# The modulation product of a hybrid diffusion backbone: eight 1,024-row slices against two stationary columns, before and after they are spread over four column groups of TensorE

## What was changed

The condition's transpose `condT` becomes a tile of its own of 128 x 8 x 32, zero but for two columns. Both parts of the product now use a unit of one 128-row slice of w_ada by 2048 columns, and each unit takes four f32 matmuls of 512 columns: the q-th has the same 32 stationary columns and writes PSUM partitions 32q to 32q+31 (`ps[32 * q:32 * q + 32, 7, :]`). The first part leaves the split path: no `high`, no `low`, no `condR`. Its results lie on four partition groups, so the bias comes in six small DMAs where there were three, one DVE addition covers all, and the four-row `bcast` reads its rows from four partition groups (`mod_at`). The second part takes columns in halves of 512 of all four vectors; `row_` runs behind passes 1 and 3 alone, as one addition of 128 x 512. The DeltaNet loops of PE, DVE, ACT, POOL and the loop of loads on SP are written out, with constant semaphore values. The diff, cut to its core:

```diff
-        condT = col(2 * KC).rearrange("p (k c) -> p k c", c=2)
...
+        condT = sb("condT", [P, KC, 32])
...
-        condR = [hT[:, x].rearrange("p a b -> p (a b)")[:, 0:KC * P].rearrange("p (k m) -> p k m", k=KC) for x in range(2)]
...
-        MOD_DMAS, LAY_DMAS = 3, 12
+        MOD_DMAS, LAY_DMAS = 6, 12
...
         def sp_(u):
-            return u - U_ADB * sum(u >= a + U_ADB for a in u_adb)
+            return u - U_ADA * sum(u >= a + U_ADA for a in u_ada) - U_ADB * sum(u >= a + U_ADB for a in u_adb)
...
-        MODS = [(0, 0), (1, 0), (0, 1), (1, 1), (2, 1), (3, 1)]
+        MODS = [None, None, (0, 1), (1, 1), (2, 1), (3, 1)]
+
+        def mod_at(m, n):
+
+            return (2 * m + n, 0, 0) if m < 2 else MODS[m] + (512 * n,)
...
-                for j in range(U_ADA // 2):
-                    for h in range(2):
-                        rows(u_ada[l] + 2 * j + h, wa, 4 * h, 512 * j)
+                for k in range(U_ADA):
+                    load(u_ada[l] + k, wa[k, :, 0:2 * D])
...
-                with sp.Fori(0, 4) as i:
-                    for q in range(4):
-                        rows(u_adb[l] + q, wa, 0, i * 256 + (2 + q) * D, i, KC, 256, 4)
+                for j in range(U_ADB):
+                    n, k = j // KC, j % KC
+                    src = wa[k, :, 2 * D:6 * D].rearrange("p (q n) -> p q n", q=4)[:, :, 512 * n:512 * n + 512]
+                    load(u_adb[l] + j, src, unit(u_adb[l] + j).rearrange("p (q n) -> p q n", q=4))
...
+                for q in range(4):
+                    pool.dma_start(mod[32 * q:32 * q + 2, 0, 0:512], bc(A["b_ada"][l, 512 * q:512 * q + 512], 2)).then_inc(s_mod, 16)
+                for n in range(2):
+                    q = mod_at(1, n)[0]
+                    pool.dma_start(ngr[32 * q:32 * q + 2, 0, 0:512], bc(A["norm_g"][l, GAIN[1], 512 * n:512 * n + 512], 2)).then_inc(s_mod, 16)
...
-                cT = condT.rearrange("p k (o c) -> p k o c", o=1).to_broadcast([P, KC, P // 2, 2])
-                ocd.inc(AC(condR[0].rearrange("p k (o c) -> p k o c", c=2), cT, ACT.Copy), "hi")
-                for j in range(U_ADA):
-                    high(act, u_ada[l] + j)
-                    if j == 4 and l == 0:
-                        ss_(l, 0, lambda g: xt[:, g, :], x_there)
+                if l == 0:
+                    ss_(l, 0, lambda g: xt[:, g, :], x_there)
                 act.wait_ge(ada_v.sem, ada_v.at("mod", l))
-                omh.inc(AC(mod_hi[0][:, :], mod[:, 0, :], ACT.Copy), "h")
+                omh.inc(AC(mod_hi[0][:, 0:512], mod[:, 0, 0:512], ACT.Copy), "h")
...
-                with act.Fori(0, 4) as i:
+                for i in range(4):
...
-                pe.wait_ge(cnd_v.sem, cnd_v.at("lo", l))
-                for j in range(U_ADA // 2):
-                    for h in range(2):
-                        prod(u_ada[l] + 2 * j + h, 0,
-                             [(ps[:, j, :], condR[0][:, 4 * h + k], condR[1][:, 4 * h + k], k * 512, h + k == 0, h == 1 and k == 3)
-                              for k in range(4)])
+                for k in range(U_ADA):
+                    u = u_ada[l] + k
+                    wait_in(pe, u)
+                    for q in range(4):
+                        ins = mm(ps[32 * q:32 * q + 32, 7, :], condT[:, k, :], unit(u)[:, 512 * q:512 * q + 512],
+                                 start=(k == 0), stop=(k == KC - 1))
+                    ins.then_inc(unit_lo, 1)
...
-                with pe.Fori(0, 4) as i:
+                for i in range(4):
...
-                    def rest_(q):
-                        u = u_adb[l] + q
-                        wait_in(pe, u, i, 4)
-                        pe.wait_ge(adb_v.sem, adb_v.at("r%d" % (q - 2), l, i) if q > 1 else adb_v.at("r%d" % (q + 2), l, i - 1))
-                        for k in range(KC):
-                            ins = mm(ps[0:2, 6 + q % 2, 0:256], condT[:, k], unit(u)[:, 256 * k:256 * k + 256],
+                    def rest_(h):
+                        u, k = u_adb[l] + 4 * i + h, (4 * i + h) % KC
+                        wait_in(pe, u)
+                        for q in range(4):
+                            ins = mm(ps[32 * q:32 * q + 32, 6 + i // 2, :], condT[:, k, :], unit(u)[:, 512 * q:512 * q + 512],
                                      start=(k == 0), stop=(k == KC - 1))
                         ins.then_inc(unit_lo, 1)
...
-                dve.wait_ge(cnd_a.sem, cnd_a.at("hi", l))
-                cT = condT.rearrange("p k (o c) -> p k o c", o=1).to_broadcast([P, KC, P // 2, 2])
-                c0, c1 = (x.rearrange("p k (o c) -> p k o c", c=2) for x in condR)
-                own(init_v, "condT")
-                ocd.inc(TT(c1, cT, c0.bitcast(F32), ALU.subtract), "lo")
-                for b in range(U_ADA):
-                    low(dve, u_ada[l] + b)
                 ms_(l, 0)
                 dve.wait_ge(s_mod, 16 * MOD_DMAS * (l + 1))
-                for b in range(4):
-                    q, c = MODS[b // 2]
-                    wait_used(dve, u_ada[l] + 2 * b + 1)
-                    m = mod_row(q, c, b % 2)
-                    oad.inc(TT(m, ps[0:2, b, :], m, ALU.add), "row")
+                wait_lo(dve, u_ada[l] + U_ADA - 1)
+                oad.inc(TT(mod[:, 0, 0:512], ps[:, 7, :], mod[:, 0, 0:512], ALU.add), "row")
                 own(ada_v, "row", l)
-                oad.inc(STT(mod[32:34, 0, :], mod[32:34, 0, :], 1.0, ngr[32:34, 0, :], ALU.add, ALU.mult), "mod")
+                for n in range(2):
+                    q = mod_at(1, n)[0]
+                    mo = mod[32 * q:32 * q + 2, 0, 0:512]
+                    oad.inc(STT(mo, mo, 1.0, ngr[32 * q:32 * q + 2, 0, 0:512], ALU.add, ALU.mult), "mod")
 
                 def mod_low(c):
+                    n = 512 * (c + 1)
                     dve.wait_ge(mdh_a.sem, mdh_a.at("h", l, c))
-                    oml.inc(TT(mod_lo[:, c, :], mod[:, c, :], mod_hi[c][:, :].bitcast(F32), ALU.subtract), "l")
+                    oml.inc(TT(mod_lo[:, c, 0:n], mod[:, c, 0:n], mod_hi[c][:, 0:n].bitcast(F32), ALU.subtract), "l")
...
-                    def row_(q):
-                        wait_lo(dve, u_adb[l] + q, i, 4)
-                        m = mod[32 * q:32 * q + 2, 1, bass.ds(i * 256, 256)]
-                        oab.inc(TT(m, ps[0:2, 6 + q % 2, 0:256], m, ALU.add), "r%d" % q)
+                    def row_(n):
+                        wait_lo(dve, u_adb[l] + KC * n + KC - 1)
+                        m = mod[:, 1, 512 * n:512 * n + 512]
+                        oab.inc(TT(m, ps[:, 6 + n, :], m, ALU.add), "r")
...
-                        if v < 3:
-                            row_(v - 1)
...
-                    row_(2)
...
-                    row_(3)
-
-                own(adb_v, "r3", l, 3)
+                    if i % 2:
+                        row_(i // 2)
```

More of the change, by code:

```diff
@@ L170, in program, with ds @@
         dnx = sb("dnx", [P, WRING * 2 * UNIT + 2 * 2048 + 2048])
+        def ds(o, n):
+            return slice(o, o + n) if isinstance(o, int) else bass.ds(o, n)
         def cut(t, at, shape):
@@ L306, in program @@
         clr_v = steps("mod_cleared", 1, ["mod"])
-        init_v = steps("init_dve", 1, ["half", "condT"])
+        init_v = steps("init_dve", 1, ["half", "condZ", "condT"])
         lay_g = steps("layer_pool", 1, [("pads", 2)])
-        cnd_a = steps("cond_act", 1, ["hi"])
-        cnd_v = steps("cond_dve", 1, ["lo"])
-        ada_v = steps("ada_dve", 1, [("row", 4), "mod"])
-        adb_v = steps("adb_dve", 4, ["r%d" % q for q in range(4)])
+        ada_v = steps("ada_dve", 1, ["row", ("mod", 2)])
+        adb_v = steps("adb_dve", 2, ["r"])
         adm_v = steps("gains_dve", 1, [("mod", 3)])
@@ L680, in _ @@
                     pool.dma_start(ngh[32 * q:32 * q + 2, :], bc(A["norm_g"][l, GAIN[m]], 2)).then_inc(s_gain, 16)
-                with pool.Fori(0, 3) as i:
+                for i in range(3):
                     dn_masks(i)
@@ L713, in _ @@
                 act.sem_inc(s.sem, s.per)
-            (oi, ocd, orr, onr, oev, oga, ocv, onl, odn, okt, oat, oout, off, ofh, ort, omo, opr, omh) = (Order(s) for s in A_STEPS)
+            (oi, orr, onr, oev, oga, ocv, onl, odn, okt, oat, oout, off, ofh, ort, omo, opr, omh) = (Order(s) for s in A_STEPS)
             AC = act.activation
@@ L982, in bcast @@
             def bcast(bank, m, g):
-                q, c = MODS[m]
                 for n in range(2):
-                    for x, r in enumerate((mod_hi[c][32 * q:32 * q + 2, 512 * n:512 * n + 512], mod_lo[32 * q:32 * q + 2, c, 512 * n:512 * n + 512])):
+                    q, c, c0 = mod_at(m, n)
+                    for x, r in enumerate((mod_hi[c][32 * q:32 * q + 2, c0:c0 + 512], mod_lo[32 * q:32 * q + 2, c, c0:c0 + 512])):
                         ins = mm(ps[:, bank + n, :], selR[32 * q:32 * q + 2, g * P:(g + 1) * P], r, start=(x == 0), stop=(x == 1))
@@ L1170, in state @@
                             ins = mm(ps[:, b, 256 * x:256 * x + 256], kqv[s][:, 1 - x, 1],
```

(19 more changed lines are left out.)

16 lines of the change are left out of this document (5 added, 11 removed).

## What the kernel has to compute

```
mod = silu(cond) @ w_ada[l] + b_ada[l]      # cond: 2 rows (context, latent) x 1024; w_ada[l]: 1024 x 6144, f32
sh1, sc1, gt1, sh2, sc2, gt2 = split(mod, 6)
h = rmsnorm(x, gn[0]) * (1 + sc1) + sh1      # needs the first two vectors only
y = token_mixers(h)                          # one input projection (7712 columns) -> windowed attention | gated DeltaNet
x = x + gt1 * rmsnorm(y, gn[1])
h = rmsnorm(x, gn[2]) * (1 + sc2) + sh2
x = x + gt2 * rmsnorm(ffn(h), gn[3])         # layer 0: dense SwiGLU; layer 1: top-2-of-8 expert SwiGLU
```

## The kernel as it stood

| what | value |
|---|---|
| time, median of 3 runs (lowest to highest) | 2573.05 us (2571.41 to 2574.4) |
| profiled execution, first to last instruction | 2568.7 us |
| mean granted TensorE clock, share of full | 0.948 |
| PE busy | 2298.4 us (89%), 11956 instructions |
| DVE busy | 1774.8 us (69%) |
| ACT busy | 1185.7 us (46%) |
| POOL busy | 210.1 us (8%) |
| HBM traffic over the span | 537.74 MB, 209 GB/s |

### Its profile

The page is one execution under the profiler, slowest core; times in us unless marked ns, Lnnn a source line. Parts: engine busy times, 40 slices in busy tenths (PEclk is TensorE's granted clock), DMA queues, the critical chain, the costliest instruction groups (busy, mean ns, idle before and its releaser), DMA issues.

```text
span 2568.7 us, 33466 instructions
## 1 busy us (share of the span) xinstructions
PE 2298.4 (89%) x11956; PEld 1886.9 (73%) x11956; DVE 1774.8 (69%) x2153; ACT 1185.7 (46%) x1147; POOL 210.1 (8%) x267
## 2 busy tenths in 40 slices
PE   6999888788997899988868699999999998999994
PEld 5988656567997798756557587877777786878782
DVE  6576677564545677677654587888878887878783
ACT  4443111342333454311152376666666666667671
POOL 1020323100001012132210000000000000000000
PEclk8999999898998799999989699999999999999997
DMA  7445332152553554522224199999989898999891
GB/s 252 147 163 164 101 102 69 41 164 98 169 183 132 187 174 151 175 70 69 86 84 137 66 354 333 328 335 329 333 306 336 317 361 300 340 330 342 316 361 69
DMA packets 276942, 537.74 MB, mean 209 GB/s; under 512 B 9420, under 2 KB 89356, under 8 KB 276804
## 3 DMA queue, kind: packets, MB, share of 16 engines
q1 hardware_dynamic: 273124, 526.10, 58.7%
q0 software_dynamic: 3680, 9.80, 1.2%
HBM read 532.19 MB, written 3.67 MB: 209 GB/s over the span
## 4 chain that ended last, share of the span: by engine, by line
PE 70%; issue 14%; DVE 9%; DMA 3%; ACT 3%; POOL 1%; DVEq 0%; ACTq 0%; SPq 0%; POOLq 0%
PE ps L976 31%; PE ps L979 16%; PE ps L1035 6%; PE ps L1132 4%; ACT wsp L422 2%; PE ps L958 2%; DVE wsp L427 2%; DVE dnx L1656 2%; DMA ring<-in_w_e_down 1%; DMA ring<-in_w_ada 1%; PE ps L1162 1%; PE ps L1020 1%; PE ps L1332 1%; PE ps L1343 1%; PE ps L1163 1%
## 5 line engine op out<-in xcount | busy, mean ns | idle before, releaser
L427 DVE TENSOR_TENSOR wsp<-ring,wsp 128x2048 fp32r<-128x2048 f32 x469 | 1062.6, 2288 | 239.2 <-ACT wsp L422 238.0
L422 ACT ACTIVATE wsp<-ring 128x2048 fp32r<-128x2048 f32 x469 | 891.8, 1915 | 361.2 <-PE ps L979 212.0
L976 PE MATMUL ps<-wsp,hT 128*128 128x512 f32 (+1 forms) x3456 | 798.5, 380 | 64.8 <-ACT wsp L422 53.5
L976 PEld LDWEIGHTS ps<-wsp,hT 128*128 128x128 f32 x3456 | 615.6, 194 | 188.3 <-issue 40.1
L979 PE MATMUL ps<-wsp,hT 128*128 128x512 f32 (+1 forms) x1728 | 410.5, 371 | 1.9 <-DVE wsp L427 1.6
L979 PEld LDWEIGHTS ps<-wsp,hT 128*128 128x128 f32 x1728 | 303.5, 190 | 62.0 <-DVE wsp L427 7.6
L976 PE MATMUL ps<-wsp,fT 128*128 128x512 f32 x1072 | 270.6, 397 | 22.0 <-ACT wsp L422 20.6
L976 PEld LDWEIGHTS ps<-wsp,fT 128*128 128x128 f32 x1072 | 204.4, 192 | 66.3 <-issue 22.3
L979 PE MATMUL ps<-wsp,fT 128*128 128x512 f32 x536 | 142.9, 392 | 0.5 <-DVE wsp L427 0.5
L1035 PE MATMUL ps<-hT,wsp 128*128 128x256 f32 x1152 | 143.0, 287 | 0.0
L1035 PEld LDWEIGHTS ps<-hT,wsp 128*128 128x128 f32 x1152 | 142.1, 196 | 0.0
(11 more groups left out here) (268 smaller groups left out, 2066.4 us busy)
## 6 DMA issues: line engine op xcount, KB each, us to landing
ring<-in_w_e_gate SPq DMA_DIRECT2D x112, 1024.0 KB, 7.1
ring<-in_w_e_up SPq DMA_DIRECT2D x112, 1024.0 KB, 7.1
ring<-in_w_e_down SPq DMA_DIRECT2D x112, 1024.0 KB, 6.4
ring<-in_w_in SPq DMA_DIRECT2D x60, 1024.0 KB, 5.4
ring<-in_w_ada SPq DMA_DIRECT2D x48, 1024.0 KB, 5.3
ring<-in_w_ff_gate SPq DMA_DIRECT2D x11, 1024.0 KB, 5.3
ring<-in_w_ff_up SPq DMA_DIRECT2D x11, 1024.0 KB, 5.4
ring<-in_w_ff_down SPq DMA_DIRECT2D x11, 1024.0 KB, 5.6
```

Of the source, the lines that this page charges most:

```text
L422: act.activation(part(u, 0), unit(u), ACT.Copy).then_inc(unit_hi, 1)
L427: dve.tensor_tensor(part(u, 1), unit(u), part(u, 0).bitcast(F32), ALU.subtract).then_inc(unit_lo, 1)
L976: mm(o, (hi, lo)[x], part(u, 0)[:, c:c + wide], start=(first and x == 0), stop=False)
```

## A guess before measuring

PE was busiest; transfers paced the first part, a PE-DVE chain the DeltaNet loop. Gains 20.4 + 41.4 less 13.6 for the clock give 48.2 us: 2520.5 profiled, 2525 forecast; range 2512 to 2563.

## On the chip

The kernel now needs 1.5% less time.

The changed kernel takes 2531.0 us (median of 4 runs, 2529.7 to 2532.7) against 2573.3 for the kernel before on the same chip: ratio 0.9845, 95% interval 0.9827 to 0.9862. That is 42 us less; 48 had been forecast. The profiled execution spans 2530.1 us, 38.6 less than before's 2568.7. Ratios are always to the kernel before on the same chip; the kernel before itself took 2570.1 to 2573.3 in the different sets of runs, so differences between the medians of other kernels can be off by some 3 us.

A forecast was written before the change was run, and what follows sets the result against it.

The forecast's parts named there:

- Units at 0.9 us, the four column groups side by side: Modulation product on PE: a unit's eight f32 instructions take 0.89 us at full clock, against 3.57 one after another; chance 0.50.
- rivals with halves: Column groups overlap only by halves in program order: 1.78 us a unit, net gain 37 us, 2536; chance 0.15.
- without overlap: Column groups do not run side by side: 3.57 us a unit, net gain 11 us, 2562; chance 0.20.
- First part, layer 0: 8.5 us: Layer 0's ada product and broadcast: 7.7 earlier product end, 0.9 steps, 0.4 broadcast, less 0.5 behind ACT's splits.
- First part, layer 1: 11.9 us: Layer 1's ada product: ring slots free early, PE ends 11.6 us earlier; 0.9 and 0.4 added, 1.0 lost behind ACT's splits.
- not freed earlier: Layer 1: small transfers hold the queue first, so the product ends near 855 as now; 2537 in all; chance 0.05.
- Units 2 and 3: 2.65 and 2.25 us: DeltaNet loop pass: shorter units let `out` start 2.65 us earlier and the next pass's transposes a mean 2.25 us earlier.
- Pass of 5.8 us less without the clock: DeltaNet passes 0 to 2: gains of 0.1, 0.8, 2.65 and 2.25 us sum to 5.8; pass 3 gains 3.3.
- The clock: 13.6 us: DeltaNet loops: with less filler on PE, one or two more half-clock stretches a pass, 0.93 us each, cost 13.6 us.
- slower: PE stays cold through the six levels of each DeltaNet pass: 9.3 us a pass lost, +12.6, 2586; cold case's chance 0.10.
- the 41.4 without the clock: DeltaNet loops of both layers: the second part gains 20.7 us a layer, 41.4 in all, before the half-clock loss.
- Loops written out at no cost: DeltaNet loops: dropping register instructions gains 0 to 0.3 us a pass, taken as 0; straight-line code fetch leaves no visible gap.

## Afterwards

### Why the prediction was right, and where it was wrong

- **Units at 0.9 us, the four column groups side by side.** Right: 0.99 from start to start in the loop (296.10 to 297.09), 1.93 at half clock. The rivals with halves and without overlap are out. The Trainium skill, "TensorE: Matmul & The Clock Gate", Part 3 (Packing small matmuls), has 2.38 times for three column tiles; four gave 3.62 / 1.06 = 3.4 here.
- **First part, layer 0: 8.5 us.** Measured 7.9 at the loop's start. The last unit had landed at 34.23, as worked out (34.2); PE ended at 36.16 and not near 35, since the whole product ran at the pace of the half clock, 1.93 us a unit. (The trace's clock records of this kernel begin at 67.4, so the windows show full clock there.)
- **First part, layer 1: 11.9 us.** Measured 39.1 - 26.5 = 12.6. The ring came free at once and the product ended 19.6 us after it began, 18.7 forecast: 10.6 us of gain up to there where 11.6 had been worked out. At the broadcast it is 11.7 (821.62 for 859.80, less the 26.5); the last 0.9, between there and the loop, were not followed. The rival "not freed earlier" is out.
- **Units 2 and 3: 2.65 and 2.25 us.** From start to start they fell from 3.54 and 3.55 to 0.99 and 1.00: 2.55 each. Of the 0.7 that I took off behind pass 1 for the wider `row_`, 0.3 appeared, in the start of pass 2's clamp (3.10 for 2.82 us).
- **Pass of 5.8 us less without the clock.** Right: clean passes are 53.05 and 47.2 in the kernel with four idle matmuls, 5.85.
- **The clock: 13.6 us.** Too large. The trace of the changed kernel records 22 half-clock stretches of about 3.4 us in the eight passes (2 to 4 in each), 4 before. With one or two more in each pass I counted too few, but the two that lie partly in PE's wait cost 0.4 each, under half of the 0.93 taken; later ones, among the levels, came near it (0.7 to 0.9). The rival "slower", which needed over 8 of them a pass at 0.93, is out. Passes 0 to 2 of both layers took 323.0 us and take 295.9, 27.1 less; pass 3 twice 55.4, now 52.8 and 52.7, 5.3 less. Together 32.4 for the 27.8 forecast. Against the 41.4 without the clock, the clock took 9.0; for pass 3 the 3.3 in it was never seen by itself, so this is rough.
- **Loops written out at no cost.** This step failed, with "Code is fetched in a straight line elsewhere in the kernel without a visible gap" as its reason. Straight code does run without a gap. What the longer code moved is the head of a loop far behind it, and I had not asked what a jump there costs: it cost 13.6 us in the profile, 14 by the times of the kernel with 88 idle instructions.

The sum in the profile: 7.9 + 17.2 + 12.6 + 15.2 = 52.9 for the four places of the forecast, where it had 48.2; 1.4 more in the dense layer, 2.1 less between attention and the experts, neither looked into; 13.6 lost in the expert loop. That leaves 38.6. So the gains were 4.7 more than forecast, nearly all of it in the loops, and 13.6 were lost at a place that the forecast did not look at. That the time came within 6 us of the forecast is luck to that extent; the mechanism of the gains was right, and without the loss the time would be near 2517, which the stated range also holds.

### What to carry to other kernels

A change in the length of straight code moves every loop head behind it. After such a change lay the two traces beside each other up to the end, and look at stretches named "issue" at the jumps of long loops; a few idle instructions tell whether it is the place. An f32 product with few output rows took 1.06 us in four column groups for 3.62 in one. And where work leaves TensorE, price what it did for the clock; here four idle matmuls a pass brought 5.8 us up to the expert layer.

### What the runs showed of the hardware

- A jump of PE back over 2489 instructions takes 4.2 to 5.4 us (two in each of eleven kernels), one back over 626 or 1026 takes 0.2 to 0.3. The three forward jumps at the end, each over 1166 instructions by my count, take 3.8 to 5.2 each, before and after. Where the head is at the place called 197 above, 5.3 to 6.1 us more: the second block's packet starts at 1810.74, 3.8 us after the head ran.
- The data queue is not what makes a jump long: at the forward jumps (2495 to 2510 after) it moved nothing, and they take 3.8, 4.8 and 4.9 us all the same. At the backward jumps 90% of its 16 engines were busy in the stretch of the gap, and 92% in the same one of the kernel with four idle instructions, which has no gap.
- Column groups: the first four of a unit's eight instructions start within 0.02 us (9.933 to 9.953), the other four at 10.755 to 10.808. The kernel writes four f32 matmuls one after another, and each is two instructions; so, if the two stand together in the program, they ran out of its order. The records don't name the column group of an instruction.
